# Applying a state space norm's factor to the gate instead of the products, and reordering the banks of the first down tile

## The diff under test

The products' high and low parts are made from the unnormed value times g_ssd, tile by tile within the z stage. The factor (1 / root) multiplies the gates instead: the sum of squares is taken behind the first gate tile, the square root stands between the first two gates on ScalarE, and VectorE multiplies every gate in SBUF by the factor before it multiplies the product. In the first down tile of each half the bank with the rows is filled last instead of fourth.

```diff
         def ssd_gates(L, act, refill):
             def body(t, turn, j, k, i, is_gate, buf):
-                if not (isinstance(k, int) and k == 0):
-                    refill(L, t, turn, j)
+                refill(L, t, turn, j)
+                if isinstance(k, int) and k == 1:
+                    act.wait_ge(sums.sem, sums.at(L, 4))
+                    act.activation(conv[:, 0, :], ps[:, 7, 0:T], ACT.Sqrt, scale=1.0 / D, bias=stat[:, 7:8])\
+                       .then_inc(roots.sem, 1)
                 if is_gate:
...
-        def ssd_merge(L, low_weight):
+        def ssd_merge(L, low_weight, link):
             dve = nc.vector
             def body(t, turn, j, k, i, is_gate, buf):
                 if is_gate:
-                    if not (isinstance(k, int) and k == 0):
-                        low_weight(L, t, turn, j)
+                    low_weight(L, t, turn, j)
                     dve.wait_ge(gate_made.sem, gate_made.at(L, i + 1))
                     after(dve).then_inc(taken.sem, 1)
+                    if isinstance(k, int) and k == 0:
+                        return
+                    if isinstance(k, int) and k == 1:
+                        dve.wait_ge(roots.sem, roots.at(L, 4))
+                        link(L, dve.reciprocal(rstd[:, :], conv[:, 0, :]))
+                        dve.tensor_tensor(gate_of[0], gate_of[0], rstd[:, :], ALU.mult).then_inc(gate_scaled.sem, 1)
+                    dve.tensor_tensor(buf, buf, rstd[:, :], ALU.mult).then_inc(gate_scaled.sem, 1)
                     return
                 dve.wait_ge(used.sem, used.at(L, t + 1))
-                dve.wait_ge(gate_made.sem, gate_made.at(L, i + 1))
+                dve.wait_ge(gate_scaled.sem, gate_scaled.at(L, i + 1))
                 dve.tensor_tensor(mix[:, i, :], buf, ps[:, 2 * (j % 2), 0:T], ALU.mult).then_inc(taken.sem, 1)
                 low_weight(L, t, turn, j)
...
# TensorE
                 side(L, 5)
-                added_sum(L, 0)
                 def ssd_out(t, turn, j, k, i, is_gate, buf):
+                    if isinstance(k, int) and k == 1:
+                        added_sum(L, 0)
                     tile_in(L, t)
...
-                        for n, b in enumerate(DOWN_LAST[half] if k else fresh + [own] + ups):
+                        for n, b in enumerate(DOWN_LAST[half] if k else fresh + ups + [own]):
                             if k == 0 and b == own:
                                 pe.wait_ge(rows_out.sem, rows_out.at(L, 11 + half))
-                            if k == 0 and n >= 4:
-                                pe.wait_ge(taken.sem, taken.at(L, t0 - 4 + (n - 4) + 1 + AHEAD))
+                            if k == 0 and b in ups:
+                                pe.wait_ge(taken.sem, taken.at(L, t0 - 4 + ups.index(b) + 1 + AHEAD))
...
# ScalarE
                 def z_square(k):
                     act.wait_ge(y_value.sem, y_value.at(L, k + 1))
                     square(mix[:, k, :], wide[:, k, :])
+                    act.activation(y_hi[:, k, :], wide[:, k, :], ACT.Identity, scale=param("g_ssd", k))\
+                       .then_inc(y_hi_made.sem, 1)
                 through(act, "z", z_tile)
                 z_square(DB - 1)
-                norm(L, 4, D)
-                for k in range(DB):
-                    if k == 3:
-                        t = STAGES["out_ssd"][0]
-                        refill(L, t, t // RING, t % RING)
-                    act.wait_ge(y_value.sem, y_value.at(L, DB + k + 1))
-                    act.activation(y_hi[:, k, :], wide[:, k, :], ACT.Copy).then_inc(y_hi_made.sem, 1)
                 rows(L, 5)
                 ssd_gates(L, act, refill)
...
# VectorE
+                def y_lo_part(k):
+                    dve.wait_ge(y_hi_made.sem, y_hi_made.at(L, k + 1))
+                    dve.scalar_tensor_tensor(out=y_lo[:, k, :], in0=wide[:, k, :], scalar=param("g_ssd", k),
+                                             in1=y_hi[:, k, :].bitcast(F32), op0=ALU.mult, op1=ALU.subtract)\
+                       .then_inc(y_lo_made.sem, 1)
...
                     split(L, t, turn, j)
                     if k >= 2:
                         add_squares(L, 0, k - 1)
+                    if k:
+                        y_lo_part(k - 1)
                     if k == 2:
                         norm(L, 2)
...
                 through(dve, "z", z_tile)
                 add_squares(L, 0, DB - 1)
+                y_lo_part(DB - 1)
                 for i in range(QB):
...
-                norm(L, 4)
-                for k in range(DB):
-                    dve.scalar_tensor_tensor(out=wide[:, k, :], in0=wide[:, k, :], scalar=param("g_ssd", k),
-                                             in1=rstd[:, :], op0=ALU.mult, op1=ALU.mult).then_inc(y_value.sem, 1)
-                t = STAGES["out_ssd"][0]
-                split(L, t, t // RING, t % RING)
-                y_los(L, 0, lambda k: wide[:, k, :])
-                ssd_merge(L, split)
+                ssd_merge(L, split, link)
```

More of the change, by code:

```diff
@@ L279, in build_program @@
         kvq_lo_made = signal("kvq_lo_made", 5)
-        y_value = signal("y_value", 2 * DB)
+        y_value = signal("y_value", DB)
+        gate_scaled = signal("gate_scaled", DB)
         y_hi_made = signal("y_hi_made", 4 * DB + FF_B)
```

## The program it belongs to

```python
def rms_norm(x, g):
    xf = x.astype(jnp.float32)
    y = xf * lax.rsqrt(jnp.mean(xf * xf, axis=-1, keepdims=True) + EPS)
    return (y * g.astype(jnp.float32)).astype(x.dtype)

# ssd_branch: y is the scan's output, z a projection of the layer's input
y = rms_norm(y.reshape(b, l, D_INNER) * jax.nn.silu(z), lw["g_ssd_norm"])
o_ssd = y @ lw["w_ssd_out"]
...
# token_mixing
gates = jax.nn.sigmoid(h @ lw["w_gate"] + lw["b_gate"])
g_ssd, g_mla, g_fft = jnp.split(gates, N_BRANCH, axis=-1)
out = (g_ssd * o_ssd + g_mla * o_mla + g_fft * o_fft) @ lw["w_o"]
...
# conv_mlp
u = dwconv_centred(h @ lw["w_up"], lw["conv_ffn_w"], lw["conv_ffn_b"])
a, g = jnp.split(u, 2, axis=-1)
return (jax.nn.silu(a) * g) @ lw["w_down"]
```

## Baseline

| what | us |
|---|---|
| median of 3 runs (lowest, highest) | 1989.91 (1985.21, 1997.33) |
| profiled execution: time, span | 1987.84, 1986.1 |
| TensorE busy | 1813.4 (91%) |
| VectorE busy, ScalarE busy | 1108.3 (56%), 884.9 (45%) |
| TensorE L1336 waiting for L398 (an `after` of VectorE), 3 times | 10.5, longest 5.2 |
| TensorE L1336 waiting for the rows (ScalarE L1570), 4 times | 7.4, longest 2.0 |
| TensorE L1373 (added squares) waiting for VectorE L1879, 4 times | 4.2, longest 1.6 |
| reciprocal L1832; scaling L2013, x8; low parts L960, x8 | 2.55; 5.13; 3.83 |
| high part of a weight tile L1563; its low part L1820 | 1.06; 1.23 |
| table load of ScalarE ahead of a square root or sigmoid | 1.28 |
| window of the first layer's last z tiles, 220.00 to 249.77: VectorE busy, ScalarE busy of 29.77 | 20.50, 17.75 |

### One profiled run, no edit

The page is one execution under the profiler, slowest core; times in us unless marked ns, Lnnn a source line. Parts: engine busy times, 40 slices in busy tenths (PEclk is TensorE's granted clock), DMA queues, the critical chain, the costliest instruction groups (busy, mean ns, idle before and its releaser), DMA issues.

```text
span 1986.1 us, 31295 instructions
## 1 busy us (share of the span) xinstructions
PE 1813.4 (91%) x10806; PEld 1646.5 (83%) x10806; DVE 1108.3 (56%) x1804; ACT 884.9 (45%) x1534; POOL 35.9 (2%) x58
## 2 busy tenths in 40 slices
PE   4898989989999899999989898989999997999995
PEld 2794889669999699999968668977799996999994
DVE  1657654663334577377366567366542447754754
ACT  2543644663343454244354365356533345433432
POOL 1000000000000000000000000000000000000000
PEclk8897999999999999999989979999999999999998
DMA  7330323123344533434532213332232554333331
GB/s 306 117 117 22 109 97 128 64 75 125 128 156 152 222 96 127 159 120 142 220 111 96 85 52 101 116 117 75 72 127 85 191 201 149 122 114 125 127 110 60
DMA packets 56323, 244.14 MB, mean 123 GB/s; under 512 B 6368, under 2 KB 6448, under 8 KB 52624
## 3 DMA queue, kind: packets, MB, share of 16 engines
q1 hardware_dynamic: 49824, 181.43, 27.5%
q0 software_dynamic: 6384, 61.20, 7.9%
HBM read 238.63 MB, written 3.96 MB: 122 GB/s over the span
## 4 chain that ended last, share of the span: by engine, by line
PE 65%; issue 21%; DVE 8%; ACT 4%; DMA 1%; DVEq 0%; ACTq 0%; POOL 0%; SPq 0%; POOLq 0%
PE ps L1336 17%; PE ps L1337 17%; PE ps L1338 17%; PE ps L550 2%; PE ps L1412 1%; PE ps L642 1%; PE ps L613 1%; PE ps L676 1%; ACT w_hi L1563 1%; PE ps L1383 1%; PE ps L628 1%; DMA raw<-in_weights 1%; PE ps L518 1%; DVE rstd L1832 1%; PE ps L520 1%
## 5 line engine op out<-in xcount | busy, mean ns | idle before, releaser
L1563 ACT ACTIVATE w_hi<-raw 128x1024 fp32r<-128x1024 f32 x344 | 364.2, 1059 | 680.6 <-PE ps L1338 679.7
L1336 PE MATMUL ps<-h_hi,w_hi 128*128 128x384 f32 x1632 | 561.7, 344 | 28.8 <-DVE h_lo L1824 28.1
L1820 DVE TENSOR_TENSOR w_lo<-raw,w_hi 128x1024 fp32r<-128x1024 f32 x280 | 343.1, 1225 | 376.8 <-ACT w_hi L1563 332.4
L1337 PE MATMUL ps<-h_lo,w_hi 128*128 128x384 f32 x1632 | 553.1, 339 | 0.0
L1338 PE MATMUL ps<-h_hi,w_lo 128*128 128x384 f32 x1632 | 552.8, 339 | 0.0
L1336 PE MATMUL ps<-in_hi,w_hi 128*128 128x384 f32 x992 | 339.5, 342 | 24.2 <-DVEq L398 10.3
L1336 PEld LDWEIGHTS ps<-h_hi,w_hi 128*128 128x128 f32 x1632 | 309.4, 190 | 41.6 <-DVE h_lo L1824 21.6
L1337 PE MATMUL ps<-in_lo,w_hi 128*128 128x384 f32 x992 | 336.0, 339 | 0.0
L1338 PE MATMUL ps<-in_hi,w_lo 128*128 128x384 f32 x992 | 335.9, 339 | 0.0
L1337 PEld LDWEIGHTS ps<-h_lo,w_hi 128*128 128x128 f32 x1632 | 310.2, 190 | 1.1 <-issue 0.5
L1338 PEld LDWEIGHTS ps<-h_hi,w_lo 128*128 128x128 f32 x1632 | 309.6, 190 | 0.0
(11 more groups left out here) (250 smaller groups left out, 1700.6 us busy)
## 6 DMA issues: line engine op xcount, KB each, us to landing
raw<-in_weights SPq DMA_DIRECT2D x346, 512.0 KB, 3.3
region<-in_ada POOLq DMA_DIRECT2D x18, 2048.0 KB, 11.5
mix<-in_ada POOLq DMA_DIRECT2D x2, 1536.0 KB, 23.6
wide<-in_ada POOLq DMA_DIRECT2D x2, 1536.0 KB, 7.2
region<-in_ada POOLq DMA_DIRECT2D x2, 1536.0 KB, 7.2
region<-in_state POOLq DMA_DIRECT2D x2, 1024.0 KB, 5.1
region<-in_ada POOLq DMA_DIRECT2D x4, 512.0 KB, 8.5
out_state<-wide POOLq DMA_DIRECT2D x4, 512.0 KB, 4.0
```

Source lines behind the costliest of these rows:

```text
L1336: pe.matmul(out, ah, bh, start=start, stop=False)
L1337: pe.matmul(out, ah, bl, start=False, stop=False)
L1563: act.activation(w_hi[:, j % AHEAD, :], raw[:, nxt, :], ACT.Copy).then_inc(hi_made.sem, 1)
L1820: dve.tensor_tensor(w_lo[:, j % AHEAD, :], raw[:, (j + AHEAD) % RING, :], w_hi[:, j % AHEAD, :].bitcast(F32), ALU.subtract).then_inc(lo_ma ...
```

## Timing with the edit

Change in run time: -1.2%.

The changed kernel took 1968.51 us (median of 4 runs, 1962.41 to 1971.87) against 1991.27 us (4 runs, 1985.21 to 1997.33): ratio 0.9882, 95% interval 0.9841 to 0.9923. Its profiled execution took 1966.07 us, with a span of 1964.3 us against 1986.1. Nineteen executions of the old kernel, taken later for the experiments, have a median of 1989.27 us (1979.02 to 1993.50); against these the four of the changed kernel are 20.8 us shorter.

A forecast was written before the change was run, and what follows sets the result against it. TensorE was taken to bound the kernel (91% busy). From 1989.9 us, 8.4 at the norm (two layers) and 7 at the down tile gave 1974.5; predicted 1974, range 1967 to 1984, slower case 1994.

The forecast's parts named there:

- the norm: Norm chain behind the z tiles taken out of TensorE's way: 8.1 us less 3.9 given back, net 4.2 us a layer.
- the down tile: First down tile: TensorE's four waits for copied rows, 7.4 us in all; filling other banks first gains about 7 us.
- The chain of square root, reciprocal, scalings and low parts leaves TensorE's way: After the z tiles: TensorE's waits of 1.64 us (added squares) and 5.13 us (chain before first product) go.
- The half-speed matmuls behind the long wait go: Behind the 5.13 us wait nine matmuls start 0.32 us apart, not 0.17; removing this loss gains 1.3 us.
- VectorE's extra work in the z tiles costs 1.8 us a layer: z stage: VectorE's added 0.64 us scaling-and-subtract per tile has no room in tiles 3 to 5, costing 1.8 us.
- The table loads and the factor cost 2.1 us behind the gates: Behind the gates: second gate's bank freed 0.9 us late; reciprocal and gate scalings hold first product's bank and low weight 1.2 us.
- the late gate bank: Second gate's bank: freed some 0.9 us late, because the sqrt between two sigmoids needs 1.28 us table loads on each side.

## Looking back

### Why the prediction was right

The prediction put the gain at two places, 8.4 us at the norm and 7 us at the down tile, for a time of 1974 us; it was measured at 1968.5 us, ratio 0.9882 with an interval of 0.9841 to 0.9923. The cause of the gain is that TensorE no longer stands idle at these two places. In the traces the stretch around the norm is 9.65 us shorter in two layers, and the four first down tiles are 8.03 us shorter, 17.7 us in all. Each part alone gives its share: with the norm's part alone the kernel took 1979.28 us against 1989.27, with the order of the banks in the down tile alone 1977.33 (10 executions each and 19; by the ratios 9.3 and 8.6 us, between the medians 10.0 and 11.9).

The chances were less good than the mechanism: 0.70 stood on a change within 1% and 0.27 on more, and 1.2% was measured. The stages alone account for 0.9%, and the interval of the ratio, 0.8% to 1.6%, reaches to both sides of 1%.

The norm, term by term, for the first layer:

- *The chain of square root, reciprocal, scalings and low parts leaves TensorE's way.* Right. Two waits of TensorE in the first layer, 1.64 us for the added squares and 5.13 us for the first product, became none and 0.64. In the changed kernel the low parts of the products are made in and just behind the z stage, and only the gates wait for the factor.
- *The half-speed matmuls behind the long wait go.* Right: 1.3 us were forecast, and from the first product to the third gate it takes 4.55 us and not 5.74, 1.2 less. Behind the idle 5 us the granted clock was 0.50, that is 1.2 of 2.4 GHz; in the changed kernel, with no such wait, it stays at 1.00 (254.00 to 262.50). With the wait of the old kernel filled by 28 matmuls that nobody reads the clock stayed at 1.00 too, and the tile was 1.5 and 1.6 us shorter in the two layers. The Trainium skill, page "TensorE: Matmul & The Clock Gate", Part 1, says that the array's clock is gated by how busy TensorE has been, with a half and a full rate; these traces agree, with 0.50 after the idle stretch and 1.00 after a filled one.
- *VectorE's extra work in the z tiles costs 1.8 us a layer.* Right in size: 1.59 and 1.55 us from the second to the last z tile. The cause was only in part the one given. With five of VectorE's low parts moved behind z, 0.56 and 0.52 us were still lost; so VectorE's scaling-and-subtract costs 1.0 us. The other 0.5 us, which the prediction left out, goes with ScalarE's new high part, behind which a square root and the reciprocal that needs it come 0.51 us later.
- *The table loads and the factor cost 2.1 us behind the gates* (0.9 for a gate's bank that comes free late, 1.2 for the first product's bank and the next low weight). The total was 1.7, and the path to it was in part another: 0.64 us before the first product, where none was forecast (a copy on GpSimd held up VectorE, as the last section shows), nothing before the third gate, and a wait for a low weight before the second product that made that step 1.0 us longer than before. The forecast wait for the late gate bank did not show, because TensorE came 0.64 us later itself. In the kernel with six low parts made behind z the copy held up nothing, and this wait appeared, with 0.96 us where 0.9 were forecast; the sum of the two places was the same, 9.90 us from the second to the third gate against 9.89. So the total does not hang on the copy: without it the late bank cost as much.

The four terms were forecast to leave 4.2 us a layer; 4.70 and 4.95 were measured.

The down tile: the bank that waited for copied rows is filled last, behind the four banks of the last up tiles. Forecast 7 us, measured 8.0, or 2.06, 1.90, 2.10 and 1.97 us at the four tiles. The four banks were free in time, since TensorE waits for none of them, and they take about as long to fill as the copy of the rows was late. Nothing was handed on to a later tile. The forecast fell short because it added up idle time, 7.4 us in four waits, which the profile counts from the end of the matmul before. From start to start the same wait costs more (the kernel before, first layer):

```profile
796.26 0.33 PE L1338 MATMUL ps<-in_hi,w_lo 128*128 128x384 f32 x1
798.62 0.44 PE L1336 MATMUL ps<-in_hi,w_hi 128*128 128x384 f32 x1 [2.03 <-ACT dts L1570]
798.90 0.33 PE L1337 MATMUL ps<-in_lo,w_hi 128*128 128x384 f32 x1
```

The starts lie 2.36 and 0.28 us apart where 0.17 is usual, so the wait of 2.03 us cost 2.3.

Of the 5.5 us between the forecast of 1974 and 1968.5 us the stages explain 2.3: where the change acts they gave 17.7, and 15.4 were forecast. The rest is not shown to be the change. Of the 21.8 us between the two profiled spans, 4.55 lie ahead of the first changed instruction. That stretch of unchanged code goes with the clock granted in it. In six traces it took 212.4 us (both parts), 213.5 (norm alone), 213.7 (low parts behind z), 215.2 (old kernel, wait filled), 216.9 (old kernel) and 219.8 (down order alone), at a granted clock over 0 to 212 us of 0.94, 0.92, 0.92, 0.90, 0.89 and 0.88. The whole times go the same way: the 19 executions of the old kernel, 1979 to 1993.5 us, the 10 with the norm alone and the 10 with the down order alone are shorter the higher their mean granted clock (correlation -0.84, -0.92 and -0.84), though the 4 of the changed kernel show no such order. Why one execution is granted more than another stays open. The three shortest stretches are those of the three kernels with the norm changed, so six traces alone don't exclude that the change has a part in it; against that speaks that the ten executions with the norm alone gained 9.3 us by the ratio, no more than the 9.6 us of its stages.

### What to carry to other kernels

A factor that is one number for each column of a product's input (here a token) can be moved behind the product, so that the product starts on unnormed values and the chain of sum, root and reciprocal runs under it. Where the multiplying engine sets the time, the gain is then the wait and the slow matmuls behind it, less what the split work costs in the stage that takes it up (here 8.1 us forecast a layer, of which 4.7 and 4.95 were left). For small stalls compare the start of the same instruction in both traces, stage by stage: 19 executions of the old kernel spread over 14.5 us, nearly as much as the 17.7 us that the change gave, while the stretch around the norm repeated within 0.2 us in all traces but one, where it ran longer at half clock.

### What the runs showed of the hardware

**VectorE and GpSimd held each other up.** GpSimd copies a key block in SBUF (32x4096) just behind the z stage. Timeline of the changed kernel, first GpSimd, then VectorE (start, duration, engine, line, operation, output <- inputs; in brackets the idle time before it and what ended that):

```profile
254.26 3.60 POOL L1325 COPY region<-kpe 32x4096 f32<-32x4096 f32 x1 [17.63 <-DVE in_lo L1832]
```

```profile
254.97 3.97 DVE L1828 TENSOR_TENSOR w_lo<-raw,w_hi 128x1024 fp32r<-128x1024 f32 x1 [0.91 <-ACT w_hi L1576]
259.78 1.23 DVE L1828 TENSOR_TENSOR w_lo<-raw,w_hi 128x1024 fp32r<-128x1024 f32 x1 [0.84 <-ACT w_hi L1576]
```

A low weight (the low part of a weight tile, both inputs in SBUF) that takes 1.23 us took 3.97: it started 0.71 us after the copy and ended at 258.94, 1.08 us after the copy's end. It was so in both layers, and with the norm's part alone (3.97 to 4.04 us at four starts). VectorE frees the first gate's bank only after it, and that was the 0.64 us that TensorE waited for the first product. In the kernel with six of the eight low parts of the products made behind z the same low weight started first:

```profile
255.74 1.22 DVE L1828 TENSOR_TENSOR w_lo<-raw,w_hi 128x1024 fp32r<-128x1024 f32 x1
```

```profile
256.02 4.40 POOL L1325 COPY region<-kpe 32x4096 f32<-32x4096 f32 x1 [18.57 <-DVE in_lo L1832]
```

Now VectorE took its 1.22 us and the copy 0.8 us more than its 3.60, again in both layers. That gained nothing: TensorE waited 0.96 us for another bank one tile on. The kernel before had it too: the reciprocal beside the copy took its usual 2.55 us, but the first scaling, which reads two tensors in SBUF, took 1.42 and 1.40 us in the two layers where the median is 0.607. The Trainium skill, page "SBUF — State Buffer", section "SBUF: two separate sides", says that the two engines share a pair of ports, that whichever starts first has it for the whole instruction, and that a VectorE operation with two SBUF inputs is among those that need it; these rows agree, in both orders.

**The same wait sometimes lowered the clock and sometimes not.** In the kernel before, TensorE waits 2.03 us in the first down tile for rows that ScalarE copies. The clock behind this wait stayed at 1.00, and the tile took 6.57 us. In the old kernel with 28 matmuls that nobody reads put into the wait for the first product, the same wait (2.04 us) was followed by half clock. Two stretches behind the wait, the kernel before and then this one (window, length, busy time of PE, PEld, DVE, ACT and POOL with their instructions, granted clock, DMA share, GB/s):

```profile
798.70:801.00 2.30, 2.30 (x14) 2.30 (x15) 0.19 (x1) 0.00 (x0) 0.00 (x0) 1.00 1.08 449
```

```profile
797.20:800.60 3.40, 3.40 (x12) 3.40 (x13) 0.08 (x1) 0.00 (x0) 0.00 (x0) 0.55 0.98 414
```

The tile took 8.16 and 8.15 us in the two layers, 1.6 more, and so the 1.5 and 1.6 us gained at the first product were given back. The long wait has no fixed price either: behind its 5.1 us 9 matmuls were slow (0.52 to 0.68 us long and not 0.34) in the old kernel's first layer, and 17 in the second layer of the kernel with the down order alone. A stall's price in clock is thus not a property of its length alone; in the changed kernel, which has neither wait, neither price is paid.
